# Sixteen weight slots in four groups, each ahead of one slot of another product, in an eight-core encoder layer

### What is the reference?

```python
h = rmsnorm(x, norm_mix_pre)
aq, ak, av, bq, bk, bv, bg, zf, zb, cx, cy = split(h @ w_in)       # one input projection
oa = windowed_gqa(aq, ak, av, rel_bias, attn_sink)
ob = gla_mixer(bq, bk, bv, bg, zf, zb, ...)                        # gated linear attention
oc = rglru_mixer(cx, cy, conv_w, ..., lru_lambda)                  # conv, gates, linear recurrence
x = x + rmsnorm(concatenate([oa, ob, oc]) @ w_out, norm_mix_post)
x = x + rmsnorm(cross_attention(rmsnorm(x, norm_x_pre), rmsnorm(mem, norm_mem), xq, xk, xv, xo), norm_x_post)
x = x + rmsnorm(square(relu(rmsnorm(x, norm_ff_pre) @ w_up)) @ w_down, norm_ff_post)
```

### What was edited?

The sixteen `w_own` slots are no longer together behind BQ. In the order of transfers and in TensorE's stream, four of them stand ahead of each of the four BQ slots. The own row collects in PSUM bank 1 through that whole stretch, so `bk_ps` moves from banks 1 and 5 to 4 and 5, and `rs_tok_ps` from bank 1 to bank 3. Both groups of eight `w_own` slots are gone from their places around the `side` and `ed` sums.

```diff
@@ -78,7 +78,9 @@
 
 def weight_slots():
 
-    slots = [("w_full", i) for i in (*CX, *BQ)] + [("w_own", kc) for kc in range(KC)]
+    slots = [("w_full", i) for i in CX]
+    for i in range(GROUPS):
+        slots += [("w_own", kc) for kc in range(GROUPS * i, GROUPS * (i + 1))] + [("w_full", BQ[i])]
     slots += [("w_full", i) for i in (*BV, *AK[0:2])] + [("w_out", kc) for kc in range(12, 16)]
     slots += [("w_full", AK[2])] + [("w_out", kc) for kc in range(8, 12)] + [("w_full", AK[3])]
     slots += [("w_out", kc) for kc in range(8)]
@@ -349,10 +351,10 @@
         def row_T_ps(r):
             return banks(T_BANK[r], CPB, 4, TOK)
 
-        rel_ps, z_ps, x_ssq_ps, rs_tok_ps = ps[0:A_HEADS, 0, 0:REL], ps[0:2 * RANK, 2, 0:SEQ], ps[:, 3, 0:SEQ], ps[:, 1, 0:TT]
+        rel_ps, z_ps, x_ssq_ps, rs_tok_ps = ps[0:A_HEADS, 0, 0:REL], ps[0:2 * RANK, 2, 0:SEQ], ps[:, 3, 0:SEQ], ps[:, 3, 0:TT]
         cx_ps, odd_gate_ps, even_gate_ps = ps[:, 4:8, 0:SEQ], banks(4, C_BLKS, SEQ), banks(6, C_BLKS, SEQ)
         z_part_ps = ps[:, 2, 0:SEQ]
-        la_ps, bk_ps, bv_ps = banks(2, TT, 2 * BQK), [ps[:, b, 0:BQK] for b in (1, 5)], banks(2, TT, NB)
+        la_ps, bk_ps, bv_ps = banks(2, TT, 2 * BQK), [ps[:, b, 0:BQK] for b in (4, 5)], banks(2, TT, NB)
         side_ps, ed_ps, pair_ps = banks(4, 2, TT, BQK), ps[:, 6:8, 0:2 * ENTRIES * TOK], ps[OWN1:P, 6:8, 0:2 * ENTRIES * TOK]
         bqk_ps = banks(0, 2 * B_HEADS, TOK)
         k_ps, v_ps = [ps[:, b, 0:SEQ] for b in (1, 0)], [ps[:, b, 0:A_KV * A_DIM] for b in (2, 3)]
@@ -487,8 +489,14 @@
                 mm = pe.matmul(rs_tok_ps[:, tok:tok + 1], rs_all[:, tok * P:(tok + 1) * P], ident[:, 0:1], start=True, stop=True)
             mm.then_inc(rs_tok_mm, 1)
 
+            def own_columns(kc):
+                product(SLOT["w_own", kc], ROW_BANK[OWN_ROW], lambda n: own_h(kc), kc == 0, kc == KC - 1)
+
             pe.wait_ge(rel_ready, 1)
-            for i, s in enumerate(BQ):
+            for i in range(GROUPS):
+                for kc in range(GROUPS * i, GROUPS * (i + 1)):
+                    own_columns(kc)
+                s = SLOT["w_full", BQ[i]]
                 arrive(s)
                 for c in range(GROUPS):
                     mm = pe.matmul(ps[c * TOK:(c + 1) * TOK, 0, :], own_h(GROUPS * i + c), slot(s)[:, c, :],
@@ -501,7 +509,7 @@
                     pe.wait_ge(rs_tok_ready, 1)
                 for kc in range(GROUPS * i, GROUPS * (i + 1)):
                     for tok in range(TT):
-                        mm = pe.matmul(bk_ps[tok], h_all[:, kc, tok * P:(tok + 1) * P], weights(BQ[0], kc)[:, BQK:2 * BQK],
+                        mm = pe.matmul(bk_ps[tok], h_all[:, kc, tok * P:(tok + 1) * P], slot(s)[:, kc % GROUPS, BQK:2 * BQK],
                                        start=(kc == 0), stop=(kc == KC - 1))
                 mm.then_inc(slots_used, 1)
                 if i == 0:
@@ -528,12 +536,6 @@
             pe.wait_ge(bk_ready, 1)
             gates(0, 1)
 
-
-            def own_columns(kc):
-                product(SLOT["w_own", kc], ROW_BANK[OWN_ROW], lambda n: own_h(kc), kc == 0, kc == KC - 1)
-
-            for kc in range(8):
-                own_columns(kc)
 
             pe.wait_ge(la_ready, 1)
             pe.wait_ge(gate_sig, 2)
@@ -548,10 +550,6 @@
                     mm = pe.matmul(ed_ps[s * B_KEY:(s + 1) * B_KEY, hd // 2, hd % 2 * ENTRIES * TOK:(hd % 2 + 1) * ENTRIES * TOK],
                                    la[OWN1:P, 1, s, hd * B_KEY:(hd + 1) * B_KEY], decay_m[:, s, :], start=True, stop=True, tile_position=(OWN1, s * B_KEY))
             mm.then_inc(ed_mm, 1)
-
-
-            for kc in range(8, KC):
-                own_columns(kc)
 
             def values(i):
                 s = SLOT["w_full", BV[i]]
```

### Where does the old version spend its time?

The page is one execution under the profiler, slowest core; times in us unless marked ns, Lnnn a source line. Parts: engine busy times, 40 slices in busy tenths (PEclk is TensorE's granted clock), DMA queues, the critical chain, the costliest instruction groups (busy, mean ns, idle before and its releaser), DMA issues.

```text
span 788.6 us, 6060 instructions; the slowest of 8 cores (779.9 to 788.6 us)
## 1 busy us (share of the span) xinstructions
PE 561.0 (71%) x2658; PEld 192.6 (24%) x2658; DVE 79.1 (10%) x162; ACT 85.5 (11%) x136; POOL 4.3 (1%) x13
## 2 busy tenths in 40 slices
PE   4999999999686568656556566666565566566565
PEld 3766544776221146100100000100001000010000
DVE  4163514100200001000100000000000000000000
ACT  2012716001205120000100000000000000000000
POOL 0010000000000000000000000000000000000000
PEclk9887888878886898655565655555556555555555
DMA  8999799979999999999999999999999999999994
GB/s 261 344 329 344 235 339 344 342 258 322 338 335 344 342 342 335 338 343 342 339 336 342 339 344 339 342 339 339 338 338 340 345 333 330 347 344 342 332 338 173
DMA packets 36169, 259.02 MB, mean 328 GB/s; under 512 B 4072, under 2 KB 4080, under 8 KB 5040
## 3 DMA queue, kind: packets, MB, share of 16 engines
q1 hardware_dynamic: 35712, 256.27, 95.6%
q0 software_dynamic: 432, 2.37, 1.1%
HBM read 258.36 MB, written 0.27 MB: 328 GB/s over the span
## 4 chain that ended last, share of the span: by engine, by line
DMA 67%; PE 30%; DVE 1%; ACT 1%; issue 0%; SPq 0%
DMA ring<-in_w_up 30%; DMA ring<-in_w_down 21%; DMA ring<-in_xk 8%; PE ps L424 7%; DMA ring<-in_xo 5%; PE ps L457 4%; PE ps L561 4%; DMA ring<-in_xv 3%; PE ps L600 2%; PE ps L504 2%; PE ps L602 2%; DMA ring<-in_w_full 1%; PE ps L711 1%; PE ps L522 1%; PE ps L701 1%; PE ps L494 1%
## 5 line engine op out<-in xcount | busy, mean ns | idle before, releaser
L424 PE MATMUL ps<-ring,gla_area 128*32 128x512 f32 x840 | 181.0, 955 | 110.4 <-DMA ring<-in_w_down 68.1
L424 PE MATMUL ps<-ring,h 128*32 128x512 f32 x576 | 123.7, 965 | 66.6 <-DMA ring<-in_w_up 65.7
L424 PEld LDWEIGHTS ps<-ring,gla_area 128*32 128x32 f32 x840 | 23.1, 134 | 255.2 <-issue 184.1
L424 PEld LDWEIGHTS ps<-ring,h 128*32 128x32 f32 x576 | 15.7, 137 | 170.7 <-DMA ring<-in_w_up 158.6
L948 DVE TENSOR_TENSOR gained<-ps,post_gain 128x512 f32<-128x512 f32 x3 | 2.1, 692 | 452.0 <-ACT squares L779 452.0
L457 PE MATMUL ps<-h_all,ring 128*128 128x256 f32 x128 | 35.0, 442 | 11.0 <-DMA ring<-in_w_full 11.0
L766 ACT ACTIVATE stage<-ps,stat 128x512 f32<-128x512 f32 x5 | 3.4, 687 | 290.1 <-PE ps L424 290.1
L561 PE MATMUL ps<-ring,h_all 128*128 128x512 f32 x64 | 34.1, 701 | 0.0
L457 PEld LDWEIGHTS ps<-h_all,ring 128*128 128x128 f32 x128 | 28.6, 225 | 16.5 <-issue 11.5
L561 PEld LDWEIGHTS ps<-ring,h_all 128*128 128x128 f32 x64 | 14.1, 222 | 19.2 <-issue 19.2
L504 PE MATMUL ps<-ring,h_all 128*128 128x256 f32 x64 | 18.0, 445 | 0.0
(11 more groups left out here) (229 smaller groups left out, 333.5 us busy)
## 6 DMA issues: line engine op xcount, KB each, us to landing
ring<-in_w_down SPq DMA_DIRECT2D x60, 1024.0 KB, 33.8
ring<-in_w_up SPq DMA_DIRECT2D x59, 1024.0 KB, 33.5
ring<-in_w_own SPq DMA_DIRECT2D x16, 1024.0 KB, 24.8
ring<-in_w_full SPq DMA_DIRECT2D x15, 1024.0 KB, 20.2
ring<-in_xk SPq DMA_DIRECT2D x15, 1024.0 KB, 32.5
ring<-in_xv SPq DMA_DIRECT2D x15, 1024.0 KB, 34.3
ring<-in_xo SPq DMA_DIRECT2D x15, 1024.0 KB, 33.5
ring<-in_xq SPq DMA_DIRECT2D x13, 1024.0 KB, 17.2
```

What stands on the lines that cost most here:

```text
L424: mm = pe.matmul(ps[n * TOK:(n + 1) * TOK, bank, :], chunk(n), slot(s)[:, n, :], start=start, stop=stop, tile_position=(0, n * TOK))
```

### How fast was the old version?

| | |
|---|---|
| median of 3 runs | 783.42 us (783.38 to 794.25) |
| the profiled execution's own time; span of its slowest core | 790.76 us; 788.6 us |
| spans of the eight cores | 779.9 to 788.6 us |
| TensorE matmuls busy | 561.0 us (71%) |
| VectorE, ScalarE busy | 79.1 us, 85.5 us |
| moved by DMA | 259.02 MB, mean 328 GB/s |
| chain that ended last | DMA 67%, TensorE 30%, VectorE 1%, ScalarE 1% |

### What happened to the run time?

The kernel now needs 1.7% more time.

| | before | after |
|---|---|---|
| median | 785.29 us (783.38 to 794.25, 4 runs) | 798.03 us (796.17 to 799.12, 4 runs) |
| ratio | | 1.017, 95% interval 1.0144 to 1.0196 |
| spans of the eight cores in the profile | 779.9 to 788.6 us, mean 782.5 | 784.5 to 794.1 us, mean 790.1 |
| TensorE matmuls busy, slowest core | 561.0 us | 551.5 us |
| chain that ended last | DMA 67%, TensorE 30% | DMA 71%, TensorE 26% |

The change costs 1.7%. The ratios here are taken from the fast runs alone, without those in which one die was in a slower state, so they need not be the quotient of the medians. The first fence shows windows of the changed kernel's core 0, with the columns of the earlier trace rows: busy us of each engine, granted clock, DMA share, GB/s.

What follows compares the result with a forecast made beforehand. Transfers bound the kernel from about 224 us, so TensorE's return of the second AK slot sets the end; 3.5 + 1.6 - 0.5 = 4.6 us later there and at the end gave 787.5 us, range 782.5 to 792 us.

Steps and rivals of the forecast that it cites:

- The first pause vanishes and is worth nothing: Transfers near 80 to 90 us: their pause of some 4.4 us goes, but the ring fills 4.4 us sooner, gaining nothing.
- wait 1.6 us for the sigmoid: Side matmuls behind the gates write banks ScalarE's sigmoid reads until 85.4 us; gates end at 83.8, so 1.6 us are uncovered.
- A wait of 3.5 us for the last BQ block: The last BQ block, now 24th in order, lands at 92.2 us; TensorE would reach it at 88.7 us, waiting 3.5 us.
- 4.6 us later at the second pause, and as much at the end: TensorE gives back the second AK slot, where transfers pause near 158 to 168 us, 4.6 us later; the end moves equally.
- the clock rises after the waits and wins them back: TensorE's clock, granted at 0.81, rises after the waits, blocks land sooner: 780 us; no separate chance given.

Runs made afterwards that it cites:

- the kernel with eight slots ahead: Changed kernel, but only four `w_own` slots ahead of each of the first two BQ slots, the other eight between gates and side sums: 788.16 us, 1.0039 of before.

### Why was the prediction wrong?

The forecast was 787.5 us with a range of 782.5 to 792 us, against 783.42 us before: slower by 4 us, from a sum of 4.6 us. Measured were 798.03 us against 785.29: slower by 12.7 us. The direction and the mechanism were right, the size was not.

**The main cause of the loss.** The transfers bring a block of 1 MiB in 3.05 us, and TensorE is done with a `w_own` block in about 1.07 us. With all sixteen of these cheap blocks ahead of the last BQ block, TensorE runs out of blocks, and its dear work (the last BQ slot, the fold, the gates, 9.4 us at the full clock) stands behind the last block to land. In two profiles TensorE then waited 9.3 and 11.9 us for blocks (mean of the cores) and ended the second AK slot, for whose buffer the transfers wait, at 170 us. The transfers, whose buffers were all full by then, stood for 11.0 and 9.4 us. In the old order at its usual clock (profiled with only the PSUM banks moved) TensorE ended that slot at 152.7 us, and the transfers stood for 0.5 us. The mean span of the cores is the time of the transfers plus these pauses: 779.7 us in 17 runs of the kernel before, 789.9 us in the four runs of the changed kernel. The rest of the loss is spread: the slowest core lay about 3 us above that mean before, and 4 to 7 us after.

Two changes to the kernel show the cause. With only the last four `w_own` slots put behind the last BQ slot and the gates, and the same PSUM banks as the changed kernel, the pauses were 0.9 us and the kernel took 787.43 us against 789.69 of the kernel before, while the changed kernel beside it took 805.21. With half of each `w_own` block loaded, which leaves out part of the own columns, the changed order took 770.40 us and the old order 772.35, so the order cost nothing. Nor is a low clock the cause: in its second profile the changed kernel had 1.00 on five of the eight cores in 105 to 150 us, and its ratio was 1.017 as in the first.

**"The first pause vanishes and is worth nothing": right.** On the profiled core the transfers rose from 190 to 345 GB/s in 80 to 90 us and fell from 281 to 168 GB/s in 158 to 168 us. What counted was when TensorE gave back the second AK slot.

**"The side sums", small products that now stand right behind the gates, "wait 1.6 us for the sigmoid": right, 1.75 us** on all eight cores. This wait stood in the run with half loads too, which was no slower than its control. It is one term of the delay, not the cause.

**"A wait of 3.5 us for the last BQ block": mis-sized, 8.8 us on that same core**, in four waits for the last blocks. The last block was put at 92.2 us by dividing all bytes by the size of a block; it was used at 95.6, which is 3.4 us. At 80.7 us TensorE got the 19th block, when the bytes moved would have made 20 (319 GB/s x 80 us, less 4.6 MB, is 20.9 MB). That the missing block was spread over several transfers under way is my reading, not shown. The other 1.9 us of waits cost nothing: TensorE had begun this stretch 2.2 us sooner, at 50.8 us and not at 53.0, and waited that time away. So the last BQ block was 6.9 us late, not 3.5.

**What the sum lacked: TensorE is slower behind its waits.** On core 0 the last BQ slot, the same matmuls, took 7.6 us and not 5.6. On core 6 in the second run of the changed kernel it took 7.5 us behind a wait, where the kernel with the last four slots moved took 4.8 us without one. With this term the delay of the first BV slot on core 0 adds up: 6.9 us for the block, 2.0 for the slower slot and 1.75 for the sigmoid, less 1.5 that the fold, the gates and the side sums saved at a higher clock, make 9.1 us, twice the forecast.

**The step that failed most: "4.6 us later at the second pause, and as much at the end", read on the slowest core of an execution 7 us above the median, and added to the median.** The profile before is of an execution at 790.76 us, and the forecast was worked out on its slowest core and added to 783.42 us. On that core the granted clock was low, 0.84 up to 230 us, so TensorE was already late and the transfers already paused for 10.5 us. The usual run has 0.5 us of pauses. The cores of the other die had that already in the profile, as the view of all cores shows their spans shorter:

```profile
die 0 (median of its cores): 784.4 us, clock 0.659
die 1 (median of its cores): 780.3 us, clock 0.670
```

On the four cores of the other die the clock was 0.89 to 0.90, TensorE began the BV slots at 98.0 to 99.3 us and ended the second AK slot at 154 to 155 us, and the pauses were 0.5 us or less. The change brought all eight cores to the same point, for the transfers paced them all: the first BV slot began at 112.5 to 115.7 us. That is 9.1 us later on core 0 and 13 to 18 us later on the other die. Where TensorE had been ahead, the change cost more, and the pauses became 8 to 14 us. Against the profile at 790.76 us the profiled run of the changed kernel was 5.4 us slower; against the usual run the kernel lost 12.7 us.

That the forecast of 4.6 us was near the 5.5 us by which core 0's span grew was partly luck. The delay at the first BV slot was twice the forecast there, and more than half of it was gone again by the end of the second AK slot.

**The rival, "the clock rises after the waits and wins them back": half true, both ways.** Core 0, 150 to 190 us, before and after:

```profile
150.00:190.00 40.00, 40.00 (x184) 28.39 (x183) 1.83 (x4) 1.93 (x3) 0.00 (x0) 0.79 0.87 291
150.00:190.00 40.00, 40.00 (x252) 29.22 (x251) 5.22 (x10) 3.20 (x5) 0.00 (x0) 0.92 0.74 234
```

The granted clock rose from 0.79 to 0.92, and a delay of 9.1 us at the first BV slot was 3.9 us at the end of the second AK slot. Cores 1 to 3 won back 2 to 4 us, the cores of the other die at most 1.5. In the second run of the changed kernel two cores stayed at 0.87 and then 0.76, ended that slot at 178 us, and set the time: 801.2 us where a core at 1.00 had 783.5. The 780 us of the rival were not seen.

**What stays open.** The kernel before was profiled only in a run at 790.76 us, slower than its median, so the pauses of its usual run are known from the kernel with the two PSUM moves alone (0.5 us), which stands in for it. The 0.4% of the kernel with eight slots ahead has no place in its profile. The pauses account for the mean span and not for the span of each core: those of core 0 grew by only 1.2 us by the DMA share, while by 230 us it had moved 1.4 MB less (315 to 309 GB/s), which are 4 us. Why two cores kept a low clock is not shown.

### What carries over to other kernels?

In a stream of weights through a ring, the order of blocks is a balance of two clocks: blocks that cost the engine less than their transfer let the engine run dry, dearer ones let the ring fill. So keep a dear piece of work behind which the last cheap blocks can land: with four of sixteen cheap blocks behind it, the loss of 1.7% was gone. And before summing up a delay, look at the same milestone on every core, and at how far the profiled execution lies from the median: a core whose transfers already pause has slack that the others lack.

### What did the runs show of the hardware?

- Behind a row of waits TensorE ran at half speed. In the second run of the changed kernel, core 6, eight 128x512 products took 1.06 us behind the first wait of the last group (1.15 us), 1.07 us behind the second (2.07 us) and 1.94 us behind the third (1.64 us). The granted clock of these last was 0.50, the lower of the clock's two levels, 1.2 and 2.4 GHz, and the matmuls behind them were slow too (5.58 us against 3.72). By the Trainium skill, page "TensorE: Matmul & The Clock Gate", section "HAM oscillation — how this bites in real kernels", a wait for DMA between groups of matmuls can throttle the clock so that the next group starts cold. The trace agrees. The windows of that core behind the second and the third wait, granted clock third from the end:

```profile
93.00:95.90 2.90, 1.07 (x8) 0.16 (x8) 0.00 (x0) 0.00 (x0) 0.00 (x0) 0.81 0.98 353
95.90:98.00 2.10, 2.02 (x9) 0.35 (x9) 0.00 (x0) 0.01 (x1) 0.00 (x0) 0.50 0.98 328
```

- The granted clock differs between cores and runs of the same program. In unbroken work it was 0.81 on core 0 of the kernel before (80 to 90 us); in 120 to 150 us of the changed kernel's second run it was 0.81 on core 6 and 1.00 on core 2. By the Trainium skill, page "TensorE: Matmul & The Clock Gate", section "Seeing it yourself", a peak-current limiter holds a whole die's clock at 13/16, which is 0.81, while three or more of its cores run dense matmuls. The runs agree with the level. They do not agree on the rest: cores 4 and 5, on the die of core 6, had 1.00 in the same 30 us, and with half loads all eight cores had 0.96 to 1.00 in 105 to 150 us, in dense matmuls too. So here the measurement decides.
